# One down tile of every expert loaded by three DMAs of 112, 8 and 8 partitions, in a one-core decoder-step kernel

**Profile.** How to read it: one execution, slowest core, us unless ns; L and a number is a source line. 1 busy time by engine, 2 the same in 40 slices (tenths; PEclk the granted TensorE clock), 3 DMA queues, 4 the chain that set the end, 5 groups by cost and what they waited for, 6 DMA issues and landing times.

```text
span 1521.5 us, 32855 instructions
## 1 busy us (share of the span) xinstructions
PE 1421.3 (93%) x15085; PEld 867.7 (57%) x15085; DVE 454.8 (30%) x743; ACT 334.1 (22%) x529; POOL 42.8 (3%) x87
## 2 busy tenths in 40 slices
PE   6999899999999898899998899999987999999975
PEld 3995588989989657544633335435424335345333
DVE  3663664344576824402002002001111010020132
ACT  3653354333355443400010000000000000000001
POOL 3001100000000100000000000000000000000000
PEclk9999899999999999999999999999999999999997
DMA  9657868985567799599999999999999999999992
GB/s 345 237 193 273 329 218 282 320 303 193 182 248 276 282 400 355 218 410 423 401 421 424 408 419 425 412 418 403 407 423 410 422 423 409 421 413 408 420 424 85
DMA packets 108225, 528.12 MB, mean 347 GB/s; under 512 B 5939, under 2 KB 28569, under 8 KB 78386
## 3 DMA queue, kind: packets, MB, share of 16 engines
q1 hardware_dynamic: 101650, 504.42, 83.7%
q0 software_dynamic: 5520, 18.30, 3.5%
q10 hardware_dynamic: 912, 3.24, 0.6%
HBM read 516.86 MB, written 9.08 MB: 346 GB/s over the span
## 4 chain that ended last, share of the span: by engine, by line
PE 58%; DMA 18%; issue 16%; DVE 5%; ACT 1%; POOL 1%; SPq 0%; DVEq 0%; POOLq 0%; ACTq 0%
PE psum L1269 27%; PE psum L1281 12%; DMA ring<-in_moe_w_gate_up 5%; DMA e_ring<-in_moe_w_gate_up 4%; DMA ring<-in_moe_w_down 4%; PE psum L855 3%; PE psum L856 3%; PE psum L857 3%; PE psum L773 2%; DMA e_ring<-in_moe_w_down 2%; PE psum L1291 1%; PE psum L971 1%; DMA ring<-in_ada_w 1%; PE psum L820 1%; DVE w_lo L1972 1%
## 5 line engine op out<-in xcount | busy, mean ns | idle before, releaser
L1269 PE MATMUL psum<-e_ring,xe 128*32 128x512 f32 (+1 forms) x3024 | 286.0, 533 | 13.9 <-DMA e_ring<-in_moe_w_gate_up 13.1
L855 PE MATMUL psum<-hh,w_hi 128*128 128x264 f32 x864 | 250.7, 290 | 8.5 <-DVE hl L2101 2.6
L856 PE MATMUL psum<-hl,w_hi 128*128 128x264 f32 x864 | 246.7, 286 | 0.0
L857 PE MATMUL psum<-hh,w_lo 128*128 128x264 f32 x864 | 246.5, 285 | 0.0
L1269 PE MATMUL psum<-ring,xe 128*32 128x512 f32 (+1 forms) x2352 | 236.2, 555 | 9.4 <-DMA ring<-in_moe_w_gate_up 9.4
L1269 PEld LDWEIGHTS psum<-e_ring,xe 128*32 128x32 f32 x3024 | 101.6, 111 | 190.8 <-issue 178.0
L1972 DVE TENSOR_TENSOR w_lo<-ring,w_hi 128x1024 fp32r<-128x1024 f32 (+1 forms) x132 | 158.0, 1207 | 141.5 <-ACT w_hi L1537 141.4
L855 PEld LDWEIGHTS psum<-hh,w_hi 128*128 128x128 f32 x864 | 164.8, 191 | 20.2 <-issue 13.2
L1269 PEld LDWEIGHTS psum<-ring,xe 128*32 128x32 f32 x2352 | 78.0, 110 | 162.4 <-issue 143.7
L2551 DVE TENSOR_TENSOR act_e<-act_e,psum 128x1536 f32<-128x1536 f32 (+3 forms) x16 | 22.1, 1379 | 481.4 <-PE psum L1269 481.4
L856 PEld LDWEIGHTS psum<-hl,w_hi 128*128 128x128 f32 x864 | 165.0, 191 | 0.0
(11 more groups left out here) (416 smaller groups left out, 1372.1 us busy)
## 6 DMA issues: line engine op xcount, KB each, us to landing
e_ring<-in_moe_w_gate_up SPq DMA_DIRECT2D x40, 1792.0 KB, 15.8
ring<-in_moe_w_gate_up SPq DMA_DIRECT2D x24, 2048.0 KB, 19.6
ring<-in_moe_w_gate_up SPq DMA_DIRECT2D x24, 1792.0 KB, 16.0
ring<-in_ada_w SPq DMA_DIRECT2D x20, 2048.0 KB, 10.4
e_ring<-in_moe_w_gate_up SPq DMA_DIRECT2D x24, 1536.0 KB, 17.9
ring<-in_moe_w_down SPq DMA_DIRECT2D x24, 1536.0 KB, 17.8
ring<-in_moe_w_down SPq DMA_DIRECT2D x16, 2048.0 KB, 16.6
e_ring<-in_moe_w_down SPq DMA_DIRECT2D x16, 2048.0 KB
```

The source lines that it names most:

```text
L855: eng.matmul(to, wh, ah, start=start, stop=False)
L856: eng.matmul(to, wh, al, start=False, stop=False)
L857: return eng.matmul(to, wl, ah, start=False, stop=stop)
L1269: last = eng.matmul(outs[r][s * STRIP:(s + 1) * STRIP, :].rearrange("p (c i) -> p c i", c=4), tokens[:, r * STRIP:(r + 1) * STRIP], pieces ...
```

**Timings so far.**

- time, median of 3 runs: 1521.78 us (1518.85 to 1526.4)
- time of the profiled execution: 1523.23 us
- its span in the profile: 1521.5 us
- granted TensorE clock, mean: 0.977
- TensorE matmul busy: 1421.3 us (93%)
- chain that ended last: PE 58%, DMA 18%, issue 16%
- bytes moved by DMA: 528.12 MB, mean 347 GB/s

**Task.**

```python
def swiglu(h, w_gate_up, w_down):
    a, b = jnp.split(h @ w_gate_up, 2, axis=-1)
    return (jax.nn.silu(a) * b) @ w_down

def moe_swiglu(h, w_router, b_router, w_gate_up, w_down):
    logits = (h @ w_router).astype(jnp.float32) + b_router.astype(jnp.float32)
    top_val, top_idx = lax.top_k(logits, TOP_K)
    top_w = jax.nn.softmax(top_val, axis=-1)
    gates = jnp.sum(jax.nn.one_hot(top_idx, N_EXPERTS, dtype=jnp.float32) * top_w[..., None], axis=-2)
    y = jnp.zeros_like(h)
    for e in range(N_EXPERTS):          # w_gate_up[e]: 1024 x 7168, w_down[e]: 3584 x 1024, all float32
        y = y + gates[..., e:e + 1] * swiglu(h, w_gate_up[e], w_down[e])
    return y
```

**Modification.** Tile 19 of every expert, the fourth of its down tiles (4 rows of the weights for each partition, 2 MB), is loaded by three DMAs, of partitions 0 to 111, 112 to 119 and 120 to 127. They are issued one after another on the same queue, and each adds 16 to the same semaphore. The wait for a tile counts what the two more DMAs add: 32 more for tile 19 itself, and 32 more for each expert that is past, for all tiles of that buffer. The bytes, the buffers and the order of the tiles stay.

```diff
@@ -112,6 +112,8 @@
 DOWN_CHUNKS = (4, 4, 4, 4, 3, 3, 3, 3)
 PER_E = UP_TILES + len(DOWN_CHUNKS)
 EARLY_TILE = ("ada", 30)
+PARTED = 19
+PARTS = ((0, 112), (112, 8), (120, 8))
@@ -490,7 +492,9 @@
 
         def expert_landed(eng, it, j):
 
-            eng.wait_ge(e_loaded[j % E_RING], it * (PER_E // E_RING * 16) + (E_LAND0[j % E_RING] + 16 * (j // E_RING + 1)))
+            more = 16 * (len(PARTS) - 1) if j % E_RING == PARTED % E_RING else 0
+            eng.wait_ge(e_loaded[j % E_RING], it * (PER_E // E_RING * 16 + more)
+                        + (E_LAND0[j % E_RING] + 16 * (j // E_RING + 1) + (more if j == PARTED else 0)))
@@ -607,6 +611,10 @@
                     expert = eng.value_load(expert_no[0:1, n // PER_E:n // PER_E + 1], min_val=1, max_val=NE - 1)
                 to, src = load(n, expert)
                 eng.wait_ge(S["tile_used"], n - E_RING + 1)
+                if n % PER_E == PARTED:
+                    for lo, size in PARTS:
+                        eng.dma_start(to[lo:lo + size], src[lo:lo + size]).then_inc(e_loaded[n % E_RING], 16)
+                    continue
                 eng.dma_start(to, src).then_inc(e_loaded[n % E_RING], 16)
```

**Forecast.** The prediction took the load stream to bound the kernel where the change acts. About half of the up to 5 us relief from engine balance was to come through: 1521.8 - 2.5 = about 1519 us, range 1511 to 1527.

**After the run.** Change in run time: +6.8%.

The changed kernel takes 1626.24 us (median of 6 runs, 1620.72 to 1637.35), against 1524.68 us for the kernel before (6 runs): ratio 1.0682, 95% interval 1.0659 to 1.0704. It is 101.6 us slower, 12.7 us for each of the 8 experts.

What follows compares the result with a forecast made beforehand.

Steps and rivals of the forecast that it cites:

- The load stream bounds the kernel in the experts: Expert windows: DMA engines' share 1.01 at 417 to 423 GB/s; TensorE waits for tiles at most 2 to 4 us.
- The 16 further issues, 5.3 us of SyncE, lie off the path: SyncE, two more issues per expert at 0.333 us: hidden, since tiles land a median of 17.3 us after issue.
- At 420 GB/s each engine carries 26 GB/s, so a row takes 0.63 us, in the DMAs of the change too, and 112 rows are seven for each engine: Tile 19's DMAs: a 16 KB row takes one engine 0.63 us; the 112 rows give each engine seven.
- What can act is the balance of the engines, 5 us either way: 16 DMA engines, nine rows or seven, eight times: up to 5 us gained or lost; likeliest gain 2.5 us.
- The strongest way to a slower kernel ends near 1530 us: Engines level or a loaded one lags: all 5 us added, small DMAs add tenths each; slower by over 0.5%: 0.11.

**Why the prediction was wrong.**

Predicted was about 1519 us (range 1511 to 1527, within 0.5%); measured were 1626.24 us against 1524.68, 6.8% slower.

The main cause is where the engines write. Loaded by DMAs of 112, 8 and 8 partitions, the rows of the tile are paired with the engines otherwise than in a DMA over all 128, and in the full stream a row written so takes about twice as long and slows the rows of other engines. In the kernel before a 16 KB row takes 0.61 us and the stream runs at 420 GB/s. With the tile in 112, 8 and 8 partitions the rows of the DMA of 112 take 1.25 us and those of the small ones 1.31 and 1.39, and a 12 KB row of the tile behind takes 0.75 us where it took 0.46. In the dip that this makes in one expert all engines are busy for 25 us at 213 GB/s; the bytes missing there are worth 12.4 us, and eight such dips 99 us (an estimate). That it is the destination and not the number of DMAs, their size, the rows read or the number of engines is shown by two kernels that, from the second expert on, load only the first 64 rows of the tile, by the same eight DMAs of eight rows. Written to eight neighbouring partitions they make the kernel 72 us slower (1593.19 against 1521.13 us), written to eight partitions that lie 4 apart 4 us slower (1525.49 us), and the mean time of a 16 KB packet over the experts is 0.733 us in the one and 0.623 us in the other.

Point by point:

- *The load stream bounds the kernel in the experts.* Right: the rate of the stream fell, and the time went with it.
- *The 16 further issues, 5.3 us of SyncE, lie off the path.* Right: with three DMAs of the same bytes, split by columns over all 128 partitions, the kernel took 1522.27 us, ratio 1.0007.
- *At 420 GB/s each engine carries 26 GB/s, so a row takes 0.63 us, in the DMAs of the change too, and 112 rows are seven for each engine.* This is the step that failed. The count of rows holds, as the packets sorted by engine show, but the time of a row does not: it was 1.25 us in the DMA of 112 partitions, and 1.19 us for rows that ended before the small DMAs began. It depends on where the row is written. The rows of the kernel before were all of DMAs over 128 partitions and could only show the rate of that pairing of engines and partitions; the prediction carried it over to a DMA of another shape.
- *What can act is the balance of the engines, 5 us either way.* It is not the main term, and the engines with seven rows gained nothing. The loads are nine and seven rows as it said, and the two kinds of engine needed 11.4 and 8.9 us for the tile, where every engine should have needed about 5. With 112 + 16 partitions, where every engine has eight rows, the kernel still took 1615.02 us, ratio 1.063, against 1.0682 with the change.
- *The strongest way to a slower kernel ends near 1530 us.* Wrong by nearly 100 us, for the same reason: it priced the small DMAs by their number and load alone, and gave the DMA of 112 partitions no price of its own.

The traces don't name which engine writes which partition. What the runs show is that for eight engines the pairing "engine i to partitions 4i to 4i + 3 and 32 + 4i to 32 + 4i + 3" costs almost nothing, and that the neighbouring order costs about 10 us for each tile. The Trainium skill has such a pairing: in "DMA: Bandwidth & Descriptors", section "The descriptor swizzle", a transfer to 128 partitions gives engine 0 the partitions 0 to 3 and 32 to 35, and each engine writes one port of SBUF; in "SBUF — State Buffer", section "Door 1: The DMA port swizzle", the port follows from the same bits of the partition number. The two half-tile runs agree with it (0.623 against 0.733 us for a packet). The prediction cited the Trainium skill only for which engines eight partitions use, and so looked at the load of the engines and not at where they write. On that point the trace agrees as far as it goes: a DMA of eight partitions ends on eight engines, and both small DMAs are on the same ones, as far as they can be followed; that they are the lowest-numbered no row shows.

A first form of the cause fell too: that only the engines of one DMA get in each other's way. Then eight DMAs of 16 rows should have lost about 40 us when written to partitions 8 apart, and about 118 when written to neighbours; they took 1616.85 and 1626.71 us. The engines are several us out of step, so that a row in the wrong place can also meet engines that are at another tile: this would explain the dip of 25 us, in which the tile ahead and the two tiles behind have slow rows too. Who stands in whose way is argued, not shown. It can't be only the owner of the partition: in the half-tile kernel with neighbouring partitions the eight engines that wrote nothing of the half tile took 0.80 us for a 12 KB row in place of 0.46, though by that pairing no other engine wrote to their partitions.

**What to carry to other kernels.**

In a stream that saturates the DMA engines, cut a tile along its columns and leave every DMA on all 128 partitions; this rests on one kernel, in which three such DMAs were free, while 112 + 8 + 8, 112 + 16 and 8 x 16 partitions of the same 2 MB cost 12 to 13 us each time. Read the DMA share together with the GB/s: engines that are busy at half the rate have slow packets, and the time of one packet of known size tells it at once. Before the shape of a DMA is changed, ask which engine will write which partitions, and who else is writing at that time: a rate measured on DMAs of one shape need not hold for another.

**What the runs showed of the hardware.**

- Packets of 16 KB take 0.61 us at the median in the stream over 128 partitions, and up to 1.9 us in the dip from 946 us on, while the profile calls the engines fully busy (share 1.00 at 213 GB/s).
- Parting one tile of 24 (2 of 44 MB of an expert) costs the stream 12.7 us, more than twice the 5 us that the whole tile takes at 420 GB/s; packets of tiles that were not parted slow down as well (12 KB rows of the next tile 0.75 us in place of 0.46).
- A DMA of 112 partitions gave each of 16 engines seven rows, and two DMAs of eight partitions gave one row each to the same eight engines. The rows of the first took 1.25 us, and 1.19 us before the small ones began.
- Engines that move nothing of a badly placed DMA are slowed too: 0.80 us for a 12 KB row in place of 0.46.
- Partition order alone is worth 68 us here: eight DMAs of 8 rows to neighbouring partitions 1593.19 us, the same rows to partitions 4 apart 1525.49 us.
